# A hybrid decoder step on one core: the delta heads, in pairs before, now in two streams offset by half a pass

## The chip, the core and the metric

The kernel runs on one core of one Trainium2 chip. TensorE (PE) multiplies, VectorE (DVE) and ScalarE (ACT) work on what PE leaves in its accumulation memory (PSUM, the tile `ps`) and on SBUF, GpSimd (POOL) does little here, and SyncE's queue (SP) issues the transfers. Each engine takes its own instructions in the order in which they were written and waits on semaphores for the others. The metric is the device time of one execution in microseconds. TensorE's clock has two levels, 1.2 and 2.4 GHz; the profile gives the granted level as a share, 0.50 or 1.00.

## The reference

A two-layer decoder is run once for a prompt of 256 tokens and for 8 samples of 4 new tokens, 288 columns in all. The first layer mixes a gated delta rule (8 heads of 128 x 128 state) with a gated linear recurrence; the second is a latent attention; both have an MLP. Only the delta rule is touched here:

```python
def _gated_delta(q, k, v, beta, g, s0):
    ...
    gc = jnp.cumsum(chunks(g), axis=-1)
    decay = jnp.exp(jnp.where(tri, gc[..., :, None] - gc[..., None, :], -jnp.inf))
    kb = kc * bc[..., None]
    a = jnp.where(strict, jnp.einsum('nbhcd,nbhsd->nbhcs', kb, kc) * decay, 0.0)
    rhs = jnp.concatenate([vc * bc[..., None], kb * jnp.exp(gc)[..., None]], axis=-1)
    sol = lax.linalg.triangular_solve(a + eye, rhs, left_side=True, lower=True)
    ...
    def step(s, xs):
        v_new = u_i - jnp.einsum('bhcd,bhde->bhce', w_i, s)
        o_i = (jnp.einsum('bhcd,bhde->bhce', q_i * jnp.exp(g_i)[..., None], s)
               + jnp.einsum('bhcs,bhse->bhce', qk_i, v_new))
        s = (s * jnp.exp(g_last)[..., None]
             + jnp.einsum('bhcd,bhce->bhde', k_i * jnp.exp(g_last - g_i)[..., None], v_new))
```

## The kernel before, in words

The kernel takes the 256 prompt tokens of a head as two chunks of 128 and the 32 sample tokens as a third, small one. Per head this is the work, with the names that the rows show. **Keys and rows:** PE transposes k and v (six transposes from the staged copy `qkv`), and spreads two rows of decays and betas over all partitions with two products of eight rows (`rows,ones`). VectorE makes the decay matrices `dec`, copies the betas (`BB`) and scales v (`vb`); ScalarE scales k (`kd`) and takes exponentials (`Eb`, `dec`). **Grams:** PE multiplies k by k and q by k (six products of `qkv`). VectorE makes of them the matrix to be inverted and the attention matrix (`AQ`), and the first step of the inverse (`Bt`, `T`, kept with its transpose in `TT`). **Levels:** the inverse is built in `LEVELS - 1` = 6 levels. In each, PE multiplies AQ by T (I call this q, two products), VectorE masks it (`Qs`), PE multiplies Qs by T both ways (t, four products), and VectorE subtracts (`TT`). Each of the four steps needs the one before. Level 1 also has 32 x 32 products for the samples. **Values and states:** value0 (`vb,TT`), the old samples (`kq,S`: sixteen products of 8 columns with the eight old states `S8`), state1 (`vn,kd`, `AQ,vn`, and a transpose of `XT`), cross1, value1 (`R`, `Rs`), state2, and the new samples (`Vm,kd`: two products of 512 columns, with 32 rows). VectorE scales `S8`, makes `R` and `Rs`, `Vm` (the sample values masked for each of the eight samples), `S2`, the outputs, and adds into S8; then a small copy raises `head_end`.

Each head has its own set of tiles, `m.g[0]` or `m.g[1]`, and its own half of PSUM (four banks each, `b = 4 * x`). A pass takes two heads, one per set; four passes run in a hardware loop (`Fori`). Inside a pass every stage is written for head 0 and then for head 1, on each engine:

```python
        for n in range(1, LEVELS):
            for x, b, g, q, k, v in both:
                pe.wait_ge(m.g_lt, 12 * t + (2 * n + x - 1))
                for c in range(2):
                    last = mm(ps[:, b, 128 * c:128 * c + 128], g.AQ[:, 0, 128 * c:128 * c + 128], g.TT[:, 0, c, :],
```

So the products of one head stand between the dependent steps of the other. A pass begins when `head_end` of the pass before has been raised for its set: ScalarE copies the heads' q, k and v into `g.qkv`, and PE starts on `g_stage`. After the last head ScalarE and PE wait for `head_end` too.

Of the kernel before, what the change touches and what calls it, by code (L numbers as in the profile page):

```python
# [25 lines left out]
ds = bass.ds  # L26
# [164 lines left out]
def semaphores(nc, ctx, m):  # L191
# [4 lines left out]
    def sems(names):  # L196
# [17 lines left out]
    m.gate_act, m.mixh_done, m.mixl_done, m.head_end, m.g_stage, m.g_eb = sems(  # L214
        "gate_act mixh_done mixl_done head_end g_stage g_eb")
# [228 lines left out]
def sync_program(sp, m, a):  # L444
# [101 lines left out]
    def heads(t):  # L546
        for x, g in enumerate(m.g):
            if not isinstance(t, int):
                sp.wait_ge(m.o_s8[x], 16 * t)
                sp.wait_ge(m.o_s2[x], 16 * t)  # L550
            sp.dma_start(g.S8[:], st[:, :, ds(2 * t + x, 1), :].rearrange("k b h v -> k b (h v)")
                         ).then_inc(m.s8_full[x], 16)
        for x, g in enumerate(m.g):
            sp.wait_ge(m.s2_done, 2 * t + (x + 1))
            sp.dma_start(a["gdn_p"][0, 0, ds(2 * t + x, 1), :, :].rearrange("h k v -> (h k) v"), g.S2[:]
                         ).then_inc(m.o_s2[x], 16)
        for x, g in enumerate(m.g):
# [122 lines left out]
def tensor_program(pe, m):  # L680
# [172 lines left out]
    def heads(t):  # L853

        both = [(x, 4 * x, g, g.qkv[:, 0, :], g.qkv[:, 1, :], g.qkv[:, 2, :]) for x, g in enumerate(m.g)]
        for x, b, g, q, k, v in both:
            pe.wait_ge(m.g_stage, 2 * t + (x + 1))

            for d, y in ((0, k), (1, v)):
                for c0, n, c in TOK:  # L860
                    last = tr(ps[0:n, b + d, 128 * c:128 * c + 128], y[:, c0:c0 + n], 128)
            last.then_inc(m.g_tr, 1)
            pe.wait_ge(m.g_row, 2 * t + (x + 1))
            for d in range(2):
# [36 lines left out]

        for x, b, g, q, k, v in both:
            pe.wait_ge(m.g_inv, 2 * t + (x + 1))
            mm(ps[:, b, 0:128], g.TT[:, 1, 0, :], g.vb[:, 0, :], True, True).then_inc(m.g_v0, 1)
        for x, b, g, q, k, v in both:
            pe.wait_ge(m.s8_full[x], 16 * t + 16)
            for s in range(BS):
                last = mm(ps[:, b + 3, 64 + 8 * s:72 + 8 * s], g.S8[:, s, :],
                          g.kq[:, s, :, :].rearrange("p a t -> p (a t)"), True, True)
            last.then_inc(m.g_xs, 1)  # L910
        for x, b, g, q, k, v in both:
            pe.wait_ge(m.g_vn0, 2 * t + (x + 1))
            mm(ps[:, b, 128:256], g.kd[:, 0, :], g.vn[:, 0, :], True, True).then_inc(m.g_s1, 1)
            mm(ps[:, b + 1, 0:128], g.vn[:, 0, :], g.AQ[:, 1, 0:128], True, True)
            pe.wait_ge(m.g_xt, 2 * t + (x + 1))
            tr(ps[0:NS, b + 1, 384:512], g.XT[:], 128).then_inc(m.g_xtr, 1)
        for x, b, g, q, k, v in both:
            pe.wait_ge(m.g_s1c, 2 * t + (x + 1))
            mm(ps[:, b + 2, 0:128], k[:, 128:256], g.S1[:], True, True).then_inc(m.g_x1, 1)
        for x, b, g, q, k, v in both:  # L920
            pe.wait_ge(m.g_rs, 2 * t + (x + 1))
            mm(ps[:, b + 2, 128:256], g.TT[:, 1, 1, :], g.R1[:], True, True).then_inc(m.g_v1, 1)
            mm(ps[0:NS, b + 3, 384:512], g.Ts[0:NS, 1, :], g.Rs[0:NS, :], True, True).then_inc(m.g_vs, 1)
        for x, b, g, q, k, v in both:
            pe.wait_ge(m.g_vn1, 2 * t + (x + 1))
            mm(ps[:, b, 256:384], g.kd[:, 1, :], g.vn[:, 1, :], True, True).then_inc(m.g_s2, 1)
            mm(ps[:, b + 1, 128:256], g.S1[:], g.qe[:, 128:256], True, False)
            mm(ps[:, b + 1, 128:256], g.vn[:, 1, :], g.AQ[:, 1, 128:256], False, True)
            pe.wait_ge(m.g_vns, 2 * t + (x + 1))
            mm(ps[:, b + 1, 256:NT], g.vn[0:NS, 2, :], g.AQ[0:NS, 1, 256:NT], True, True).then_inc(m.g_o, 1)  # L930
        for x, b, g, q, k, v in both:
            pe.wait_ge(m.g_vm, 2 * t + (x + 1))
            for d in range(2):
                last = mm(ps[:, b + 2 + d, :], g.kd[0:NS, 2, :],
                          g.Vm[0:NS, 4 * d:4 * d + 4, :].rearrange("p b v -> p (b v)"), True, True)
            last.then_inc(m.g_ds, 1)
    with pe.Fori(0, HG // 2) as t:
        heads(t)
# [353 lines left out]
def scalar_program(act, m):  # L1292
# [144 lines left out]
    conv3 = m.conv[:].rearrange("p (a h) n -> p a h n", a=3)  # L1437

    def heads(t):
        both = [(x, 4 * x, g) for x, g in enumerate(m.g)]  # L1440
        for x, b, g in both:
            act.wait_ge(m.head_end, 2 * t + (x + 1))
            A(g.qkv[:], conv3[:, :, ds(2 * t + x, 1), :].rearrange("p a h n -> p a (h n)"), ACT.Copy
              ).then_inc(m.g_stage, 1)
        for x, b, g in both:
            act.wait_ge(m.g_row, 2 * t + (x + 1))
            act.wait_ge(m.g_tr, 2 * t + (x + 1))
            for c, n in ((0, 128), (1, 128), (2, NS)):
                last = A(g.kd[0:n, c, :], ps[0:n, b, 128 * c:128 * c + 128], ACT.Copy,
                         scale=g.sc1[0:n, 6 + c:7 + c])  # L1450
            last.then_inc(m.g_kd, 1)
        for x, b, g in both:
            act.wait_ge(m.g_diff, 2 * t + (x + 1))
            A(g.Eb[:], ps[:, b + 2, 0:NT], ACT.Exp).then_inc(m.g_eb, 1)
            A(g.dec[:, 0:SEQ], g.dec[:, 0:SEQ], ACT.Exp)
            A(g.dec[0:NS, SEQ:NT], g.dec[0:NS, SEQ:NT], ACT.Exp).then_inc(m.g_dec, 1)
        for x, b, g in both:
            act.wait_ge(m.g_v0, 2 * t + (x + 1))
            A(g.vn[:, 0, :], ps[:, b, 0:128], ACT.Copy).then_inc(m.g_vn0, 1)
# [883 lines left out]
```

## Time and profile before

| | us |
|---|---|
| median of 3 runs (range) | 3251.92 (3251.34 to 3265.85) |
| the profiled execution | 3249.31 |
| its span, first to last instruction | 3247.3 |
| delta heads, 463.0 to 698.2 of the span | 235.2 |
| PE busy in these | 217.1 |
| VectorE busy in these | 142.0 |
| ScalarE busy in these | 32.2 |

Busy times of the engines overlap, so they don't add up to the span. A PE that is busy may still run at half its clock; the windows therefore have the granted clock beside the busy time. In the timelines a row starts with its start and its length in us, merged rows have a count, and the brackets say how long the engine had been idle and who ended it.

### The profile page before, as it was taken

How to read it: one execution, taken by the hardware profiler on the slowest of the kernel's cores; microseconds unless marked ns; L12 is line 12 of the kernel's file. 1: busy time of each engine (PE TensorE's matmuls, PEld its weight loads, DVE VectorE, ACT ScalarE, POOL GpSimd, SP SyncE). 2: the span in 40 equal slices, each digit the busy share in tenths (PEclk: the TensorE clock that was granted, in tenths of full speed). 3: DMA queues.
4: the chain of work that ended last, by engine and by line, in shares of the span. 5: the costliest groups of instructions: out<-in, count | busy, mean ns of one | idle time of the engine just before them, and what ended most of it. 6: DMA issues, size and time to landing. Idle time of an engine off the chain costs nothing.

```text
span 3247.3 us, 53011 instructions
## 1 busy us (share of the span) xinstructions
PE 3047.1 (94%) x21878; PEld 2889.6 (89%) x21878; DVE 1603.6 (49%) x1713; ACT 1117.0 (34%) x1078; POOL 158.5 (5%) x139
## 2 busy tenths in 40 slices
PE   8999559979999999999999789989999999999998
PEld 7999437759999999999999788549999999999997
DVE  6655345655544444444456555335544444444454
ACT  4433321113433433323334233223433433333334
POOL 4201000001100000000002000002000000000001
PEclk9999857779999999999999899989999999999999
DMA  6555200114555555555544350465555555555542
GB/s 190 158 150 162 79 14 28 55 40 146 161 163 168 163 162 167 168 160 164 167 156 155 99 168 27 117 184 159 164 160 168 166 161 164 168 163 162 166 156 94
DMA packets 455812, 456.40 MB, mean 141 GB/s; under 512 B 22313, under 2 KB 440170, under 8 KB 455613
## 3 DMA queue, kind: packets, MB, share of 16 engines
q1 hardware_dynamic: 455728, 455.23, 46.5%
q8 instruction: 59, 0.97, 0.1%
q14 instruction: 25, 0.20, 0.0%
HBM read 446.97 MB, written 8.22 MB: 140 GB/s over the span
## 4 chain that ended last, share of the span: by engine, by line
PE 88%; DVE 7%; ACT 3%; issue 2%; DMA 0%; SPq 0%; POOL 0%; ACTq 0%; DVEq 0%; POOLq 0%
PE ps L1276 86%; PE ps L1283 2%; ACT Wh L1306 1%; DVE Wl L1669 1%; DVE TT L1957 1%; DVE S L1980 0%; DMA gw<-in_lru_wi 0%; DVE acc L1780 0%; DVE ckT L2171 0%; DVE hT L1698 0%; DVE conv L1863 0%; DVE mx L2183 0%; DVE lm L1836 0%; DVE csrow L1820 0%; DMA xtok<-in_x_prompt 0%
## 5 line engine op out<-in xcount | busy, mean ns | idle before, releaser
L1669 DVE TENSOR_TENSOR Wl<-W,Wh 128x2048 fp32r<-128x2048 f32 (+2 forms) x408 | 909.1, 2230 | 1085.4 <-ACT Wh L1306 1084.8
L1306 ACT ACTIVATE Wh<-W 128x2048 fp32r<-128x2048 f32 (+2 forms) x408 | 758.0, 1860 | 1165.6 <-PE ps L1276 1165.5
L1276 PE MATMUL ps<-Ah,Wh 128*128 128x288 f32 x3344 | 990.6, 296 | 18.0 <-DVE Wl L1669 18.0
L1276 PE MATMUL ps<-Ah,Wl 128*128 128x288 f32 x3344 | 989.3, 296 | 0.0
L1276 PE MATMUL ps<-Al,Wh 128*128 128x288 f32 x3344 | 989.2, 296 | 0.0
L1276 PE MATMUL ps<-Bh,Wh 128*128 128x288 f32 x2704 | 798.6, 295 | 10.4 <-DVE Bl L1998 10.4
L1276 PE MATMUL ps<-Bh,Wl 128*128 128x288 f32 x2704 | 799.2, 296 | 0.0
L1276 PE MATMUL ps<-Bl,Wh 128*128 128x288 f32 x2704 | 799.0, 296 | 0.0
L1276 PEld LDWEIGHTS ps<-Ah,Wh 128*128 128x128 f32 x3344 | 629.0, 188 | 21.0 <-DVE Wl L1669 15.9
L1276 PEld LDWEIGHTS ps<-Al,Wh 128*128 128x128 f32 x3344 | 629.6, 188 | 0.4
L1276 PEld LDWEIGHTS ps<-Ah,Wl 128*128 128x128 f32 x3344 | 629.3, 188 | 0.3
L1276 PEld LDWEIGHTS ps<-Bh,Wh 128*128 128x128 f32 x2704 | 508.6, 188 | 11.4 <-issue 11.2
L1276 PEld LDWEIGHTS ps<-Bl,Wh 128*128 128x128 f32 x2704 | 508.9, 188 | 0.1
L1276 PEld LDWEIGHTS ps<-Bh,Wl 128*128 128x128 f32 x2704 | 508.8, 188 | 0.0
L2256 POOL TENSOR_TENSOR sqt<-hT 128x576 f32 x40 | 49.8, 1244 | 2442.1 <-DVE hT L1698 2429.2
L1512 ACT ACTIVATE usq<-u 128x576 f32<-128x576 f32 x64 | 43.9, 686 | 193.8 <-DVE u L2018 193.8
L2257 POOL TENSOR_TENSOR ssacc<-ssacc,sqt 128x576 f32<-128x576 f32 x40 | 66.1, 1653 | 3.1
L2020 DVE TENSOR_TENSOR Al<-usq,Ah 128x576 f32 (+1 forms) x32 | 24.3, 759 | 54.4 <-ACT Ah L1513 54.4
L2020 DVE TENSOR_TENSOR Bl<-usq,Bh 128x576 f32 (+1 forms) x32 | 24.3, 758 | 54.3 <-ACT Bh L1513 54.3
L1780 DVE SCALAR_TENSOR_TENSOR acc<-pre,par,acc 128x312 f32<-128x312 f32 x96 | 48.0, 541 | 4.3 <-DVE acc L1780 0.2
L2018 DVE SCALAR_TENSOR_TENSOR u<-ps,rB 128x576 f32<-128x576 f32 x64 | 48.1, 751 | 0.0
L1694 DVE SCALAR_TENSOR_TENSOR Bl<-hT,par,Bh x32 | 34.5, 1120 | 21.9 <-ACT Bh L1327 21.9
(405 smaller groups left out, 2337.1 us busy)
## 6 DMA issues: line engine op xcount, KB each, us to landing
W<-in_w_up SPq DMA_DIRECT2D x128, 1024.0 KB, 5.8
W<-in_w_down SPq DMA_DIRECT2D x128, 1024.0 KB, 5.3
W<-in_w_in_a SPq DMA_DIRECT2D x48, 1024.0 KB, 5.4
W<-in_w_ple_gate SPq DMA_DIRECT2D x32, 1024.0 KB, 5.3
W<-in_w_out_a SPq DMA_DIRECT2D x16, 1024.0 KB, 5.3
CK<-in_cache_ckv SPq DMA_DIRECT2D x64, 256.0 KB, 2.6
W<-in_w_o_c SPq DMA_DIRECT2D x16, 1024.0 KB, 5.3
W<-in_w_in_c SPq DMA_DIRECT2D x8, 1024.0 KB, 5.3
```

The lines of the kernel that those rows point to most:

```text
L1276: return m.nc.tensor.matmul(out, w, x, start=start, stop=stop)
L1283: return m.nc.tensor.transpose(out, x, m.ident[0:x.shape[0], 0:x.shape[0]])
L1306: last = A(x, w, ACT.Copy)
L1512: own.after(A(m.usq[:], m.u[:], ACT.Square))
L1669: last = TT(low, w, f(high), SUB)
L1694: last = STT(Xl[:, t, :], m.hT[:, t, :], m.par[:, ds(n * 2 + (gcol + i), 1)], f(Xh[:, t, :]), MUL, SUB)
L1780: last = STT(o, x_w, g, o, MUL, ADD) if w else TS2(o, x_w, g, None, MUL)
L1957: TT(flat, flat, ps[:, b + 2, :], SUB).then_inc(m.g_lt if n < LEVELS - 1 else m.g_inv, 1)
L2018: STT(m.u[:], x, 0.0, over(m.rB[:], 2), MAX, MUL).then_inc(m.u_done, 1)
L2020: TT(Y[1][:, ds(n * 2, 2), :], m.usq[:], f(Y[0][:, ds(n * 2, 2), :]), SUB).then_inc(m.fu_done, 1)
L2256: own.after(G.tensor_tensor(m.sqt[:], x, x, MUL))
L2257: G.tensor_tensor(m.ssacc[:], m.ssacc[:], m.sqt[:], ADD).then_inc(m.ss_done, 1)
```

## The change

The loop over passes is gone; the heads are written out one after the other, still with set h % 2 and its half of PSUM. The levels of one head now alternate with the values and states of the head before it and, in levels 5 and 6, with the keys, rows and grams of the head after it. `qkv` is no longer staged: PE and VectorE read `m.conv` directly, and `keys_rows` waits for `head_end` itself. ScalarE scales v (`vb`) and copies the betas (`BB`), which VectorE did before. SyncE fetches the old states of head h + 2 once those of head h have been written. Of the diff the order on PE and VectorE and ScalarE's new piece stand here; the bodies of the stages keep their instructions but for these.

```diff
+    def keys_rows(h):
+        b, g, q, k, v = head(h)
+        pe.wait_ge(m.head_end, h + 1)
...
+    def levels(h):
+        level_q(h, 1)
+        if h > 0:
+            value0(h - 1)
+        level_t(h, 1)
+        if h > 0:
+            samples_old(h - 1)
+        level_q(h, 2)
+        if h > 0:
+            state1(h - 1)
+        level_t(h, 2)
+        if h > 0:
+            cross1(h - 1)
+        level_q(h, 3)
+        if h > 0:
+            value1(h - 1)
+        level_t(h, 3)
+        if h > 0:
+            state2(h - 1)
+        level_q(h, 4)
+        if h > 0:
+            samples_new(h - 1)
+        level_t(h, 4)
+        level_q(h, 5)
+        if h + 1 < HG:
+            keys_rows(h + 1)
+        level_t(h, 5)
+        if h + 1 < HG:
+            grams(h + 1)
+        level_q(h, 6)
+        level_t(h, 6)
+        if h + 1 < HG:
+            first_t(h + 1)
...
-            A(g.qkv[:], conv3[:, :, ds(2 * t + x, 1), :].rearrange("p a h n -> p a (h n)"), ACT.Copy
-              ).then_inc(m.g_stage, 1)
...
+        for d, y, q in ((0, g.kd, 6), (1, g.vb, 0)):
             for c, n in ((0, 128), (1, 128), (2, NS)):
+                last = A(y[0:n, c, :], ps[0:n, b + d, 128 * c:128 * c + 128], ACT.Copy,
+                         scale=g.sc1[0:n, q + c:q + c + 1])
+        last.then_inc(m.g_kd, 1)
+        act.wait_ge(m.g_bb, h + 1)
+        A(g.BB[:], ps[:, b + 3, 0:NT], ACT.Copy)
...
+    def levels(h):
+        level_q(h, 1)
+        level_t(h, 1)
+        if h > 0:
+            samples_old(h - 1)
+        level_q(h, 2)
+        level_t(h, 2)
+        if h > 0:
+            rests(h - 1)
+        level_q(h, 3)
+        level_t(h, 3)
+        if h > 0:
+            state2(h - 1)
+        level_q(h, 4)
+        if h > 0:
+            outputs(h - 1)
+        level_t(h, 4)
+        if h > 0:
+            samples_new(h - 1)
+        if h + 1 < HG:
+            scalars_rows(h + 1)
+        level_q(h, 5)
+        if h + 1 < HG:
+            decays(h + 1)
+        level_t(h, 5)
+        if h + 1 < HG:
+            decayed_q(h + 1)
+        level_q(h, 6)
+        if h + 1 < HG:
+            matrices(h + 1)
+        level_t(h, 6)
+        if h + 1 < HG:
+            first_t(h + 1)
```

PE's queue at level 2, before. The names ending in 101, 96 and 102 are of set 0, those in 127, 122 and 128 of set 1.

```order
L1276 MATMUL ps<-TT_101,AQ_96 128x128 [waits g_lt]
L1276 MATMUL ps<-TT_101,AQ_96 128x128
L884 REGISTER_ALU
L1276 MATMUL ps<-TT_127,AQ_122 128x128 [waits g_lt]
L1276 MATMUL ps<-TT_127,AQ_122 128x128
L1276 MATMUL ps<-Qs_102,TT_101 128x128 [waits g_qc]
L1276 MATMUL ps<-TT_101,Qs_102 128x128
```

The same place now, for head 1 (set 1) with the values of head 0 (set 0); `kq_109,S_113` are the old samples.

```order
L1349 MATMUL ps<-kq_109,S_113 128x8 [waits s8_full0]
L1349 MATMUL ps<-kq_109,S_113 128x8 x7
L1349 MATMUL ps<-TT_127,AQ_122 128x128 [waits g_lt]
L1349 MATMUL ps<-TT_127,AQ_122 128x128
L1349 MATMUL ps<-vn_104,kd_114 128x128 [waits g_vn0]
L1349 MATMUL ps<-AQ_96,vn_104 128x128
L1356 MATMUL ps<-ident,XT_110 32x128 [waits g_xt]
L1349 MATMUL ps<-Qs_128,TT_127 128x128 [waits g_qc]
```

Between the q and the t of a head stood the other head's q; now state1 of the head before stands there, and its old samples stand ahead of q.

PE's queue at the keys of set 0, before: the start of a pass, behind the staging on ScalarE.

```order
L1283 MATMUL ps<-ident,qkv_93 128x128 [waits g_stage]
L1283 MATMUL ps<-ident,qkv_93 128x128
L1283 MATMUL ps<-ident,qkv_93 32x128
...
L1276 MATMUL ps<-rows_99,ones 128x288 [waits g_row]
L1276 MATMUL ps<-rows_99,ones 128x288
L857 REGISTER_ALU
```

The same keys now, of head 2, between q and t of level 5 of head 1.

```order
L1349 MATMUL ps<-TT_127,AQ_122 128x128 [waits g_lt]
...
L1356 MATMUL ps<-ident,conv 128x128 [waits head_end]
L1356 MATMUL ps<-ident,conv 128x128
L1356 MATMUL ps<-ident,conv 32x128
...
L1349 MATMUL ps<-rows_99,ones 128x288 [waits g_row]
L1349 MATMUL ps<-rows_99,ones 128x288
L1349 MATMUL ps<-Qs_128,TT_127 128x128 [waits g_qc]
```

The keys moved into a level, and t of that level stands behind their waits for `head_end` and `g_row`.

VectorE's queue at levels 4 and 5, before (the levels of two heads and nothing else):

```order
L1949 TENSOR_TENSOR Qs_102<-ps,cst_84 128x256 [waits g_q]
L1946 REGISTER_ALU
L1949 TENSOR_TENSOR Qs_128<-ps,cst_84 128x256 [waits g_q]
L1957 TENSOR_TENSOR TT_101<-TT_101,ps 128x512 [waits g_tb]
L1957 TENSOR_TENSOR TT_127<-TT_127,ps 128x512 [waits g_tb]
```

The same place now, head 1's levels with the end of head 0 and the rows of head 2:

```order
L2067 TENSOR_TENSOR Vm_100<-vn_104,cst_84 32x1024 [waits g_vns]
L2070 SCALAR_TENSOR_TENSOR S_116<-S_105,Eb_97,ps 128x128 [waits g_s2]
L2036 TENSOR_TENSOR Qs_128<-ps,cst_84 128x256 [waits g_q]
L2077 COPY conv<-ps 128x256 [waits g_o]
L2078 TENSOR_TENSOR conv<-ps,oS_111 128x32
L2046 TENSOR_TENSOR TT_127<-TT_127,ps 128x512 [waits g_tb]
L2085 TENSOR_TENSOR S_113<-S_113,ps 128x1024 [waits g_ds]
L2087 COPY sc_112<-scal 128x1 [waits s8_done]
L1985 COPY sc_112<-scal 128x12 [waits head_end]
L1986 TENSOR_SCALAR rows_99<-bg,ident 8x576
```

`Vm` and `S2` now stand ahead of Qs of level 4; the add into S8, the copy that ends head 0 and the rows of head 2 stand ahead of Qs of level 5, which comes next.

## Rows read from the trace of the kernel before

**Rows 1.** Windows, one pass and the section: length, busy us (count) per engine, clock, DMA.
```profile
523.00:581.50 58.50, 54.09 (x289) 42.59 (x290) 35.67 (x95) 8.23 (x27) 0.00 (x0) 0.73 0.14 40
...
463.00:698.20 235.20, 217.08 (x1164) 170.97 (x1164) 141.97 (x383) 32.23 (x107) 0.00 (x0) 0.73 0.11 31
```

**Rows 2.** Windows over the stages of one pass, and one at a fall; columns as before.
```profile
523.00:546.30 23.30, 21.13 (x80) 15.09 (x81) 14.67 (x56) 4.54 (x14) 0.00 (x0) 0.50 0.32 90
546.30:566.80 20.50, 19.11 (x153) 17.42 (x152) 11.75 (x23) 0.83 (x4) 0.00 (x0) 1.00 0.00 0
566.80:573.60 6.80, 6.78 (x31) 6.14 (x31) 3.37 (x6) 0.91 (x6) 0.00 (x0) 0.50 0.00 0
573.60:580.40 6.80, 6.80 (x30) 3.84 (x29) 4.78 (x9) 1.02 (x4) 0.00 (x0) 1.00 0.07 19
580.40:604.30 23.90, 21.34 (x81) 15.13 (x81) 15.25 (x58) 5.10 (x14) 0.00 (x0) 0.50 0.31 88
...
566.50:568.00 1.50, 1.50 (x10) 1.50 (x10) 1.22 (x1) 0.28 (x2) 0.00 (x0) 0.60 0.00 0
```

**Rows 3.** Timeline of PE, then of VectorE, from level 2 on: start, us, what.
```profile
547.92 0.71 PE L1276 MATMUL ps<-TT,AQ 128*128 128x128 f32 x4 [0.26 <-DVE TT L1957]
548.47 0.39 PE L1276 MATMUL ps<-Qs,TT 128*128 128x128 f32 x2
...
551.20 0.71 PE L1276 MATMUL ps<-TT,AQ 128*128 128x128 f32 x4 [0.18 <-DVE TT L1957]
...
548.67 0.42 DVE L1949 TENSOR_TENSOR Qs<-ps,cst 128x256 f32<-128x256 f32 x1 [0.47 <-PE ps L1276]
...
549.56 0.69 DVE L1957 TENSOR_TENSOR TT<-TT,ps 128x512 f32<-128x512 f32 x1 [0.47 <-PE ps L1276]
```

**Rows 4.** Timeline of PE over the same pass, one row per kind of work.
```profile
523.42 1.54 PE L1283 MATMUL ps<-ident,qkv 128*128 128x128 f32 x6 [0.80 <-ACT qkv L1443]
525.32 2.28 PE L1276 MATMUL ps<-rows,ones 8*128 8x288 f32 x4 [0.36 <-DVE rows L1910]
...
531.22 5.67 PE L1276 MATMUL ps<-qkv 128*128 128x128 f32 x24
...
539.88 1.22 PE L1276 MATMUL ps<-TT,AQ 128*128 128x128 f32 x4 [0.38 <-DVE TT L1942]
...
542.67 0.80 PE L1276 MATMUL ps<-Qs,TT 128*128 128x128 f32 x2
...
544.12 0.63 PE L1276 MATMUL ps<-TT,Qs 128*128 128x128 f32 x2
...
564.64 4.86 PE L1276 MATMUL ps<-kq,S 128*128 128x8 f32 x32
...
576.89 3.68 PE L1276 MATMUL ps<-Vm,kd 32*128 32x512 f32 x8
```

**Rows 5.** Timeline of VectorE over the same pass.
```profile
528.69 0.85 DVE L1918 TENSOR_SCALAR vb<-ps,sc 128x128 f32<-128x128 f32 x3
...
534.46 0.42 DVE L1928 TENSOR_TENSOR AQ<-ps,dec 128x256 f32<-128x256 f32 x1
...
535.89 0.17 DVE L1933 TENSOR_TENSOR Bts<-AQ,cst 32x32 f32<-32x32 f32 x1
...
575.38 1.21 DVE L1971 TENSOR_TENSOR Vm<-vn,cst 32x1024 f32<-32x1024 f32 x1
...
578.89 1.22 DVE L1980 TENSOR_TENSOR S<-S,ps 128x1024 f32<-128x1024 f32 x1 [0.48 <-PE ps L1276]
```

**Rows 6.** Timeline of ScalarE over the same pass.
```profile
529.17 0.86 ACT L1449 ACTIVATE kd<-ps,sc 128x128 f32<-128x128 f32 x3 [3.02 <-PE ps L1283]
529.94 0.38 ACT L1454 ACTIVATE Eb<-ps 128x288 f32<-128x288 f32 x1
```

**Rows 7.** Timeline of PE at the start of the section.
```profile
465.90 1.54 PE L1283 MATMUL ps<-ident,qkv 128*128 128x128 f32 x6 [0.74 <-ACT qkv L1443]
...
481.94 1.22 PE L1276 MATMUL ps<-TT,AQ 128*128 128x128 f32 x4 [0.38 <-DVE TT L1942]
```

More of the change, by code:

```diff
@@ L937, in tensor_program, with head @@
-    with pe.Fori(0, HG // 2) as t:
-        heads(t)
+    def head(h):
+        return 4 * (h % 2), m.g[h % 2], m.conv[:, h, :], m.conv[:, HG + h, :], m.conv[:, 2 * HG + h, :]
+    def keys_rows(h):
+        b, g, q, k, v = head(h)
+        pe.wait_ge(m.head_end, h + 1)
+        for d, y in ((0, k), (1, v)):
+            for c0, n, c in TOK:
+                last = tr(ps[0:n, b + d, 128 * c:128 * c + 128], y[:, c0:c0 + n], 128)
+        last.then_inc(m.g_tr, 1)
+        pe.wait_ge(m.g_row, h + 1)
+        for d in range(2):
+            last = mm(ps[:, b + 2 + d, 0:NT], m.ones[0:8, :], g.rows[0:8, 1 - d, :], True, True)
+        last.then_inc(m.g_bb, 1)
@@ L940, in tensor_program @@
+    keys_rows(0)
+    grams(0)
+    first_t(0)
+    for h in range(HG):
+        levels(h)
+    value0(HG - 1)
+    samples_old(HG - 1)
+    state1(HG - 1)
+    cross1(HG - 1)
+    value1(HG - 1)
+    state2(HG - 1)
+    samples_new(HG - 1)
     pe.wait_ge(m.head_end, HG + 2)
@@ L1983, in vector_program, with head, scalars_rows, decays @@
-    own.loop(HG // 2, 6, heads)
+    def head(h):
+        g = m.g[h % 2]
+        return 4 * (h % 2), g, [[g.sc1[:, 3 * q + c:3 * q + c + 1] for c in range(3)] for q in range(4)]
+    def scalars_rows(h):
+        b, g, _ = head(h)
+        dve.wait_ge(m.head_end, h + 1)
+        V.tensor_copy(g.sc1[:], m.scal[:, h, :])
+        TS2(g.rows[0:8, :, :], m.bg[0:8, :, :], m.ident[0:8, h:h + 1], None, MUL).then_inc(m.g_row, 1)
+    def decays(h):
+        b, g, (beta, nbg, kde, gcs) = head(h)
+        dve.wait_ge(m.g_bb, h + 1)
+        for c in range(2):
+            STT(g.dec[:, 128 * c:128 * c + 128], ps[:, b + 2, 128 * c:128 * c + 128], gcs[c], up, SUB, ALU.min)
+        STT(g.dec[0:NS, SEQ:NT], ps[0:NS, b + 2, SEQ:NT], gcs[2][0:NS], up_s, SUB, ALU.min).then_inc(m.g_diff, 1)
@@ L1986, in vector_program @@
+    scalars_rows(0)
+    decays(0)
+    decayed_q(0)
+    matrices(0)
+    first_t(0)
+    for h in range(HG):
+        levels(h)
+    samples_old(HG - 1)
+    rests(HG - 1)
+    state2(HG - 1)
+    outputs(HG - 1)
+    samples_new(HG - 1)
     dve.wait_ge(m.on_sum, BASE["on_sum"] + 1)
```

407 lines of the change are left out of this document (195 added, 212 removed).

## The prediction

> **What bounds the kernel now.** I read the page first, whose row of the granted clock is low in few of its slices only, and then the stretch of the delta heads by windows: from 463 us to the last head's end at 698.1 us, 235 us, 7% of the span, is all that the change touches [rows 1]. One pass (two heads) takes 58.5 us, PE is busy in 54.1 of them, VectorE in 35.7 and ScalarE in 8.2, and the four passes are alike, mean clock 0.73 or 0.74 [rows 1]. So VectorE has 17.8 us of work per head and PE looks like the bound. But the stage windows show that much of PE's time is the low clock: 23.3 us at 0.50 from the keys to the first level, 20.5 us at 1.00 over the other levels, 6.8 at 0.50, 6.8 at 1.00, and 0.50 again [rows 2]. The levels ran at 1.2 GHz at first and at 2.4 GHz once both heads' products alternated without a gap. The clock fell behind the sixteen 8-column products of the two heads' old samples, although PE was busy 1.50 us of 1.50 in the window where it fell, and again behind the 512-column products with 32 rows [rows 2, 4]. So a head costs 29.3 us: roughly half of it at each level.
>
> The chain of one head, read from the timelines at 1.00: q (products of AQ and T) starts at 547.92 and releases Qs on VectorE at 548.67, 0.75; Qs 0.42; t (four products) starts at 548.47 and releases the update TT at 549.56, 1.09; TT 0.69; two hand-overs of 0.05. That is 3.05 us per level for one head alone [rows 3]. Before, two heads share a level in 3.28 us (547.92 to 551.20 on PE): the second head is nearly free. At 0.50, q is 1.22 and t 2.08 [rows 4], and a lone level is 4.6.
>
> **What the change removes.** Per head: ScalarE's copy of q, k and v, for which PE waits at each pass, VectorE's scaling of v (0.85) and its copy of BB (about 0.4, 288 columns) [rows 5]. ScalarE takes these two over: its scaling of kd is 0.86 per three, so v costs the same 0.86 there; BB I price at 0.38, from the Exp of the same 288 columns [rows 5, 6]. VectorE's work per head falls from 17.8 to 16.5 us. The loops go too; their back edges are at most half a microsecond three times, and the trace shows no price for written-out code; I take 0, between a gain of 1.5 us and a loss of as much.
>
> **What it adds, head by head.** A head's six levels now run alone and in the gaps PE does the values of the head before and the keys and grams of the next. If all gaps were filled without delay, a head would take six lone levels, 18.3 us. I walk one head in queue order at 1.00, time 0 at its first q, and count what ends each level late.
> Level 1: Qs waits for the rest of VectorE's first-T work, and the 32x32 products come along: +0.65; TT1 ends at 3.65.
> Level 2: behind t1 stand samples_old (sixteen instructions, about 1.8 at 1.00; the 4.86 for two heads ran partly at 0.50 [rows 4]), so q2 starts at 4.45; VectorE's product of S8 (1.22) waits for them and stands ahead of Qs2. +1.2.
> Level 3: state1, cross1 and value1 fit beside Qs and TT: +0.05.
> Level 4: Vm (1.21) and S2 (0.3) stand ahead of Qs4, and t4 stands behind the two 512-column products, 1.84 a head at 1.00 [rows 4, 5]: +1.75.
> Level 5: the largest new wait. VectorE's add into S8 (1.22) [rows 5], the copy that ends the head and the rows of the next head (0.9) stand ahead of Qs5. On PE keys_rows waits for that head_end, 0.75 idle, and then takes 0.8 for the transposes and 1.1 for the rows (1.54 and 2.28 at 0.50 [rows 4]); t5 is queued behind, and TT5 behind it. +1.95.
> Level 6: grams wait for Eb, which on ScalarE follows six scalings (1.7), BB and the new decays; then they take 1.5 (2.8 a head at 0.50 [rows 4]), and q6 is queued behind them: +1.1. The matrices (1.6 from 534.46 to 536.06 [rows 5]) delay TT6 by another 0.35.
> First T of the next head: 0.5 after TT6.
> Sum at 1.00: 18.3 + 0.65 + 1.2 + 0.05 + 1.75 + 1.95 + 1.45 + 0.5 = 25.9 us.
> The same walk with every PE step at 0.50 is bound by PE nearly throughout: q 6 x 1.05, t 6 x 1.95, grams 2.8, keys and rows 3.8, old samples 3.4, new samples 3.6, the states' and values' products about 6, the rest 1.5, waits 2: 41 us. The ends are 25.9 and 41, against 29.3 before; the clock decides between them.
>
> **The clock that I take.** In the pass shown, and by their mean in the others, it fell behind the old samples, which stood there for two heads in a row, and was back after 6.8 us of the states' and values' products [rows 1, 2]. Now one head's old samples stand between t1 and q2, full products on both sides, and keys and rows between q5 and t5. I take a fall behind the old samples in two heads of three, with the next t and the small products beside it at 0.50 (t +1.0 [rows 3, 4], the rest 0.2), and one behind keys and rows in two of five, with t5 and half the grams at 0.50 (+1.4); together +1.4, with 0.1 for a longer stretch: 27.4 us per head. This is nearer to 25.9 because the fillers of levels 2 to 4 are those states' and values' products, behind which the clock came back, and the grams and levels beside them are full 128-row products too.
> The Trainium skill (TensorE: Matmul & The Clock Gate, section on HAM oscillation) puts the loss of the full clock down to idle gaps of the engine. By that rule the fillers would hold 2.4 GHz for good and a head would take the 25.9 us of the walk. The trace does not agree: PE was busy all 1.50 us of the window in which the clock fell [rows 2]; the measurement decides.
>
> **Ends and sum.** Head 0 starts alone. From its transposes at 465.90 [rows 7]: keys and rows 3.75, decays and Eb 1.25, grams 2.85, matrices 1.65, first T 1.4: q1 at 476.8, where before it was 481.94 [rows 7]. Its levels have no fillers; I take 0.50 as before at that place: four levels 19.1, then q5, keys and rows 4.7, the rest partly at 1.00 8.2: 32.0, to 508.8. Heads 1 to 6: 6 x 27.4 = 164.4, to 673.2. Head 7 has no successor: 16.8 to the end of level 4, then 3.7 and 3.05: 696.8. Behind it its own values, alone: old samples 2.7, state1 1.0, S1 and cross1 0.8, value1 0.9, its copies and state2 1.0, Vm 1.25, new samples 2.7, the last add and copies 1.65: 12.0, to 708.8. Before, the last head ended at 698.1, the end of the section [rows 1]. The sum is 10.7 us more. The DMAs of the old states (512 KB, issued two heads ahead) hide behind a whole head. The profiled execution took 3249.3 us, so 3260.0; the median of the runs shown is 3251.9, 2.6 above it, and I forecast 3261 us. What cannot be told from no change is 0.5%, 16 us.
>
> **Rivals.**
> Mostly low clock (slower). Mechanism: a lone level leaves PE idle behind q and behind t, where the other head's products stood before, and a fall behind the old samples lasts into several levels. For it: with both heads' products side by side, level 1 still ran at 0.50 from 539.88 to 546.3 [rows 2, 4]. Against it: the stretch from state1 to value1 brought the clock back. It decides from 28.3 us per head; half at each end gives 33, +5.6 x 6 on the forecast: 3249.3 + 10.7 + 33.6 + 2.6 = 3296 us.
> The clock stays at 1.00 from head 1 on, because the fillers leave PE no gap over 0.9 us: 25.9 per head, 6 x 1.5 = 9 us below the forecast, and about 1 in the ends: 3251 us, no change. Against it: the fall in full work [rows 2]. This is what the Trainium skill's section named above would make of it.
> The waits that I count are partly hidden (faster). Place: levels 2, 4, 5 and 6, 6.35 us per head, of which half would go if VectorE's long adds and products end beside q rather than ahead of Qs. With the clock at 1.00 a head then takes 22.7: 3251 - 6 x 3.2 = 3232 us. Against it: both engines take their queues in order, and the order puts them ahead.
>
> **Chances.** Forecast 0.50, its own range 3248 to 3274; mostly low clock 0.33; full clock 0.10; hidden waits 0.07. Faster by over 0.5%: the last rival, with a little: 0.08. Slower by over 0.5%: the first rival and the upper end of the forecast: 0.38. The rest, 0.54, is no change. The range 3240 to 3294 leaves out most of the hidden waits and the upper half of the low clock.
>
> **What would show it.** The step sums stand or fall with the distance from one head's first q to the next one's: 25.9 at 1.00 throughout, 27.4 as forecast, 29.3 for none gained, over 30 for the low clock. TT1 to Qs2 and TT4 to Qs5 should be the longest gaps of a head's chain; PE should idle about 0.75 ahead of keys, on the copy that ends the head. Windows over heads 2 to 5 should have a granted clock near 0.85; 0.65 or less would make me wrong on the clock, and lone levels of 3.05 with the gaps at 4 and 5 missing would make me wrong on the walk. Outside 464 to 710 us nothing should move but the shift.

## The result: 1.3% slower

The changed kernel took 3302.8 us, median of four runs (3298.1 to 3306.0), beside 3258.9 us of the kernel before in the same comparison: a ratio of 1.013, 95% interval 1.0099 to 1.0161. The forecast was 3261 us, 42 us less; the rival "mostly low clock" had been put at 3296 us. The kernel before itself takes near 3250, 3258 or 3266 us from one execution to the next, and its profiled one was at the short end (3249.3), so the two traces lie further apart than the medians.

The profiled execution spans 3303.7 us, 56.4 more than that of before, and 55.2 of it lie in the delta heads: the last head ends at 753.3 us, before at 698.1. By windows, first the section, then heads 2 to 4 from each one's first q to the next one's (length, busy us and count of PE, PEld, VectorE, ScalarE and GpSimd, granted clock, DMA share, GB/s):

```profile
463.00:753.30 290.30, 250.69 (x1164) 199.05 (x1164) 132.24 (x352) 35.03 (x131) 0.00 (x0) 0.66 0.09 26
...
545.60:576.70 31.10, 27.34 (x145) 22.03 (x145) 16.15 (x44) 4.11 (x16) 0.00 (x0) 0.79 0.13 37
576.70:610.10 33.40, 29.92 (x145) 23.60 (x145) 16.25 (x44) 4.25 (x16) 0.00 (x0) 0.69 0.12 34
610.10:644.70 34.60, 31.48 (x145) 25.49 (x145) 16.12 (x44) 4.25 (x16) 0.00 (x0) 0.65 0.12 33
```

The section's clock fell from 0.73 [rows 1] to 0.66, and a head takes 31.1, 33.4 and 34.6 us, a cycle of 99.1 us that repeats. Before it was 29.0: half of the 57.94 us from the first q of one pass, 481.94, to that of the next, 539.88 [rows 4, 7]; the 29.3 of the prediction came from a window that was half a microsecond too long. The same 145 matmul records are 27.34 us of PE in one head and 31.48 in another: the head that ran at 0.79 is the short one. PE is busy in nine tenths of each. VectorE's work per head is 16.2 us, below the 16.5 that was worked out.

Cut at the clock's own changes, the cycle reads (columns as above):

```profile
534.50:558.40 23.90, 22.42 (x95) 19.05 (x94) 9.72 (x30) 3.54 (x14) 0.00 (x0) 0.50 0.14 40
558.40:582.30 23.90, 20.31 (x134) 15.56 (x134) 14.46 (x41) 3.88 (x16) 0.00 (x0) 1.00 0.17 48
582.30:592.50 10.20, 9.42 (x39) 7.86 (x37) 4.43 (x9) 0.78 (x3) 0.00 (x0) 0.50 0.00 0
592.50:599.40 6.90, 5.51 (x28) 3.44 (x27) 3.74 (x9) 0.41 (x2) 0.00 (x0) 0.99 0.14 40
599.40:623.30 23.90, 22.42 (x96) 19.17 (x95) 9.98 (x30) 3.29 (x13) 0.00 (x0) 0.50 0.12 36
```

The clock falls in level 5 of heads 1, 3, 4 and 6 and then stays at 0.50 for 23.9 us: the rest of level 5, level 6, and levels 1 and 2 of the next head, until state1's and cross1's products have run beside t2. In heads 3 and 6 it also falls in level 2, behind the old samples, for 10.2 us, through level 3. So 58 of 99 us run at 1.2 GHz. What the two levels do to the chain, on PE, head 2 at 1.00 from q5 on, and head 4 at 0.50 from q1 on (start, us, what, idle before and its releaser):

```profile
566.43 0.71 PE L1349 MATMUL ps<-TT,AQ 128*128 128x128 f32 x4 [0.78 <-DVE TT L2046]
567.75 0.87 PE L1356 MATMUL ps<-ident,conv 128*128 128x128 f32 x6 [0.61 <-DVE sc L2087]
568.55 1.23 PE L1349 MATMUL ps<-rows,ones 8*128 8x288 f32 x4
569.71 0.49 PE L1349 MATMUL ps<-Qs,TT 128*128 128x128 f32 x2
...
571.07 1.71 PE L1349 MATMUL ps<-conv 128*128 128x128 f32 x12 [0.20 <-ACT Eb L1524]
572.71 0.71 PE L1349 MATMUL ps<-TT,AQ 128*128 128x128 f32 x4
...
610.05 1.22 PE L1349 MATMUL ps<-TT,AQ 128*128 128x128 f32 x4 [0.61 <-DVE TT L2023]
...
614.48 3.58 PE L1349 MATMUL ps<-kq,S 128*128 128x8 f32 x16
617.91 1.20 PE L1349 MATMUL ps<-TT,AQ 128*128 128x128 f32 x4
```

At 1.00 level 5 is q5 at 566.43 to q6 at 572.71, 6.28 us, with the keys, rows and grams in it; level 1 at 0.50 is 7.86 us (610.05 to 617.91), where at 1.00 it was 4.62 in heads 3 and 6.

How PE waited over heads 1 to 6, 198.1 us (engine and line, what it waited for: us in all, times, longest):

```profile
PE ps L1349 <- DVE TT L2046: 6.8, 12, 0.8
PE ps L1349 <- DVE Qs L2036: 4.3, 10, 0.5
PE ps L1349 <- DVE TT L2023: 4.2, 7, 0.6
PE ps L1356 <- DVE sc L2087: 3.6, 6, 0.6
```

The wait that I had named as new, for the copy that ends the head (line 2087), is there in every head, 0.6 us long; all waits that PE shows are a tenth of the time, 3.5 us per head. They cannot hold the 5.6 us per head between forecast and result, unless through the clock.

### The profile page after: what moved, and what is told of

Its sections match the earlier page's. It is cut to its first block, busy times and chain, and to the rows that moved or that the text cites. A ratio compares the mean times of both kernels' runs of the same rounds, so it can differ in the third digit from the quotient of the medians.

```text
span 3303.7 us, 52751 instructions
## 1 busy us (share of the span) xinstructions
PE 3083.0 (93%) x21878; PEld 2917.7 (88%) x21878; DVE 1593.6 (48%) x1681; ACT 1120.9 (34%) x1102; POOL 158.6 (5%) x139
## 4 chain that ended last, share of the span: by engine, by line
PE 88%; DVE 7%; ACT 3%; issue 1%; DMA 0%; SPq 0%; POOL 0%; ACTq 0%; DVEq 0%; POOLq 0%
PE ps L1349 86%; PE ps L1356 2%; ACT Wh L1379 1%; DVE Wl L1744 1%; DVE TT L2046 1%; DVE S L2085 0%; DMA gw<-in_lru_wi 0%; DVE acc L1855 0%; DVE Qs L2036 0%; DVE Vm L2067 0%; DVE ckT L2322 0%; DVE hT L1773 0%; DVE Al L1804 0%; DVE conv L1938 0%; DVE mx L2334 0%
## 5 line engine op out<-in xcount | busy, mean ns | idle before, releaser
L1349 PEld LDWEIGHTS ps<-Bh,Wh 128*128 128x128 f32 x2704 | 508.5, 188 | 11.4 <-issue 11.2
L1349 PE MATMUL ps<-Qs,TT 128*128 128x128 f32 x192 | 57.4, 394 | 8.4 <-DVE Qs L2036 8.4
L1349 PEld LDWEIGHTS ps<-Qs,TT 128*128 128x128 f32 x192 | 42.0, 271 | 25.9 <-DVE Qs L2036 15.7
L2046 DVE TENSOR_TENSOR TT<-TT,ps 128x512 f32<-128x512 f32 x48 | 32.8, 684 | 62.4 <-PE ps L1349 62.4
L1349 PE MATMUL ps<-TT,AQ 128*128 128x128 f32 x192 | 47.2, 386 | 16.8 <-DVE TT L2046 11.9
L1349 PEld LDWEIGHTS ps<-TT,AQ 128*128 128x128 f32 x192 | 36.1, 265 | 23.2 <-DVE TT L2046 16.7
```

Of the source, the lines that this page charges most:

```text
L1349: return m.nc.tensor.matmul(out, w, x, start=start, stop=stop)
L2046: TT(flat, flat, ps[:, b + 2, :], SUB).then_inc(m.g_lt if n < LEVELS - 1 else m.g_inv, 1)
```

## The experiments

Two theories stood at the start. By the clock theory the queue order was walked rightly, and the loss is the 1.2 GHz of the lone levels. By the order theory the waits in the queues of VectorE and PE make the 33 us. A third, for one edit: the scalings on ScalarE hold back Eb. "Distance" is the mean of heads 1 to 6 from first q to first q; ratios are to the kernel before, beside which each ran (its median was 3251 to 3258 us). The program has eight products of 8 columns per head for the old samples. The trace shows a product as two matmul records, and where texts here say sixteen they count records; "every fourth" such product is two a head.

**e1_fill_new: hold the clock.** 128x128 products of a constant, that nobody reads, fourteen a head: twelve at PE's waits and two among the old samples. Part of the edit:

```
+    def warm(h, n):
+        for _ in range(n):
+            mm(ps[:, 4 * (h % 2) + 1, 384:512], m.ident[:], m.ident[:], True, True)
...
         level_q(h, 5)
+        warm(h, 3)
         if h + 1 < HG:
             keys_rows(h + 1)
         level_t(h, 5)
+        warm(h, 1)
```

> The changed kernel with full 128x128 products of a constant, read by nobody, put into the stretches where TensorE waits: 11 a head behind q1, q4, q5, t5, q6, t6 and the first T, one behind every fourth 8-column product, and 42 before the first head's levels. Clock theory: the heads' first q lie 33.0 us apart on average because levels 5, 6, 1 and 2 run at 1.2 GHz; with the granted clock held at 1.00 they lie about 27.7 apart (27.3 from the levels of the changed trace that ran at 1.00, 0.4 for the filler products), head 0 falls from 33.3 to some 22, and the time falls from 3303 to about 3258. Order theory (the waits of VectorE's and TensorE's queues make the 33 us, the clock only little): the fillers are extra work, the distance stays at 33 or more and the time is 3305 to 3320.

3254.8 us, ratio 1.0002 (0.9986 to 1.0019). Heads 1 to 6 by one window, then head 3 by itself:

```profile
497.52:660.62 163.10, 152.78 (x1033) 122.36 (x1033) 96.94 (x259) 24.60 (x96) 0.00 (x0) 0.99 0.14 42
...
551.50:578.50 27.00, 25.23 (x173) 20.13 (x172) 16.13 (x44) 4.10 (x16) 0.00 (x0) 1.00 0.14 42
```

163.1 / 6 = 27.2 us instead of 33.0, with more work on PE and every wait of the order still in place. The clock theory holds: 5.8 us per head are the low clock's, and in the total the loss against before is gone, with fillers ahead of the heads and in head 0 as well. Head 0 fell from 33.3 to 23.4 us.

**e2_scale_vector: the scaling back on VectorE**, in the new order:

```
-        for d, y, q in ((0, g.kd, 6), (1, g.vb, 0)):
...
-        A(g.BB[:], ps[:, b + 3, 0:NT], ACT.Copy)
...
+        V.tensor_copy(g.BB[:], ps[:, b + 3, 0:NT]).then_inc(m.g_diff, 1)
+        for c, n in ((0, 128), (1, 128), (2, NS)):
+            TS2(g.vb[0:n, c, :], ps[0:n, b + 1, 128 * c:128 * c + 128], beta[c][0:n], None, MUL)
```

> The changed kernel with the scaling of v and the copy of BB back on VectorE (behind the decays, between Qs5 and TT5). Clock theory: Eb comes 1.2 us sooner on ScalarE and TT5 up to 1.2 us later; the low clock stays; distances 32.5 to 34, time 3296 to 3315. Scaling theory (the six scalings on ScalarE hold back Eb and the grams, and with them the level behind): the distance falls by 1 to 2 us, to 31 to 32, and the time to 3285 to 3295.

3301.9 us, ratio 1.0140 (1.0101 to 1.0178): the change's own time. Two of its heads, one that ran at 1.00 and one that did not:

```profile
541.50:568.60 27.10, 22.04 (x144) 16.88 (x144) 17.14 (x48) 3.06 (x12) 0.00 (x0) 1.00 0.15 42
600.50:635.20 34.70, 31.55 (x145) 25.49 (x145) 17.34 (x48) 3.06 (x12) 0.00 (x0) 0.65 0.12 33
```

The distance was 31.9, which the scaling theory had asked for, but the time was not; and the heads, with the same instructions and no filler, differ by their clock, 27.1 against 34.7 us, not by ScalarE's work. The scaling costs nothing that these runs can tell.

**e3_pairs_rest: the old order with the rest of the change**, that is no copy of q, k and v, the scaling on ScalarE, PE's and VectorE's loops written out (ScalarE's and SyncE's loops and the times at which the old states are fetched stay as before):

```
-            pe.wait_ge(m.g_stage, 2 * t + (x + 1))
+            pe.wait_ge(m.head_end, 2 * t + (x + 1))
...
-    with pe.Fori(0, HG // 2) as t:
+    for t in range(HG // 2):
```

> The old order with two heads side by side, but with the rest of the change: no copy of q, k and v, scaling of v and copy of BB on ScalarE, TensorE's, VectorE's loops over the passes written out. Clock theory (the offset alone costs): passes 56.5 to 58.5 us, time 3244 to 3259, that is no change against before or a little less. Rival (the rest costs too, by ScalarE's longer chain ahead of Eb or by written-out code): passes of 60 us or more, 3265 or more.

3256.2 us, ratio 1.0008 (0.9992 to 1.0023). Its first three passes:

```profile
483.44:546.74 63.30, 59.98 (x289) 45.40 (x289) 32.95 (x88) 8.36 (x32) 0.00 (x0) 0.66 0.13 36
546.74:604.59 57.85, 54.40 (x288) 42.40 (x288) 32.87 (x88) 8.37 (x32) 0.00 (x0) 0.74 0.14 39
604.59:661.29 56.70, 53.64 (x288) 41.92 (x288) 32.87 (x88) 8.37 (x32) 0.00 (x0) 0.74 0.14 40
```

So the rest of the change, as far as this run has it, costs nothing, and the new order is what costs; that it is this order and not every offset shows in e8_plain below. One pass took 63.3 us with the same instructions, at 0.66: the clock's falls move in the old order too.

**e4_fill_old: fillers in the old order**, 36 a pass, in its thin stretches as well as in its waits. One of the places:

```
             for d in range(2):
                 last = mm(ps[:, b + 2 + d, :], g.kd[0:NS, 2, :], ...
+                warm(b, 1)
```

> The kernel before with full products of a constant, read by nobody, in the stretches of a pass that ran at 1.2 GHz: 30 behind the last sums ahead of the heads, and in each pass some 40 around keys, rows, grams, first T, old samples and new samples. Clock theory: the granted clock stays at or near 1.00, a pass falls from 58.5 to about 50 us and the time from 3259 to about 3220. Order theory: the stretches that ran at 1.2 GHz wait for VectorE and ScalarE anyway, passes stay at 57 to 61 us, and the time at 3250 to 3270.

3264.2 us, ratio 1.0033 (1.0019 to 1.0047): slower, against the clock theory's 3220; the time lies in the order theory's range, and the passes, 60.7 to 64.9 us, at its upper end or above it. A pass, and the stretch in it that still ran low:

```profile
543.40:608.30 64.90, 63.50 (x361) 51.28 (x361) 35.55 (x96) 7.88 (x26) 0.00 (x0) 0.79 0.12 34
...
581.60:602.10 20.50, 20.50 (x65) 14.03 (x64) 9.24 (x30) 5.11 (x14) 0.00 (x0) 0.50 0.37 102
```

The clock rose from 0.74 to 0.79 only, and PE is now busy in 63.5 of 64.9 us: the fillers add work to an engine that has hardly a wait left. The clock was not held, so the run does not decide between the two theories for the old order, and what that order would take at 1.00 stays open.

**e5_fill_keys and e6_fill_old_samples: which fall costs.** The fillers of one place only, three behind q5 and one behind t5, or one behind q1 and two among the old samples (three a head, not five):

```
         level_q(h, 5)
+        warm(h, 3)
```

```
                       g.kq[:, s, :, :].rearrange("p a t -> p (a t)"), True, True)
+            if s % 4 == 3:
+                warm(h + 1, 1)
```

> The changed kernel with four filler products a head only, three behind q5 (ahead of the wait for the end of the head before) and one behind t5. Clock theory: the fall in level 5, which two heads of three have and which keeps four levels at 1.2 GHz, goes once the clock is up; the fall behind the old samples, with its 10 us, may then come in every head. Distances 28 to 31 instead of 33.0, time 3270 to 3290. If only one of the two falls mattered, or the fillers could not hold it: 33 and 3300 or more.

> The changed kernel with five filler products a head only, one behind q1 and one behind every fourth 8-column product of the old samples. Clock theory: the fall in level 2 (one head of three) goes, the fall in level 5 stays, and levels 1 and 2 after it come back to 2.4 GHz a little sooner: distances 31 to 33, time 3285 to 3305; a larger gain would say that the old samples start most of the low stretches.

e5: 3271.5 us, ratio 1.0045 (1.0024 to 1.0065). e6: 3314.7 us, ratio 1.0169 (1.0128 to 1.0209). Heads 1 to 6 of each, and for e6 a high stretch and the low one behind it:

```profile
508.83:684.55 175.72, 154.99 (x912) 123.17 (x912) 96.85 (x259) 24.64 (x96) 0.00 (x0) 0.87 0.14 39
```

```profile
512.79:717.90 205.11, 186.60 (x901) 150.58 (x901) 97.12 (x259) 25.29 (x96) 0.00 (x0) 0.69 0.12 33
590.10:596.90 6.80, 6.17 (x34) 4.09 (x33) 4.24 (x10) 0.55 (x2) 0.00 (x0) 1.00 0.04 12
596.90:627.70 30.80, 28.58 (x119) 24.19 (x118) 12.37 (x35) 3.69 (x14) 0.00 (x0) 0.50 0.12 35
```

Four fillers at the keys bring 29.3 us per head, as the clock theory had it. From head 1 on the fall of level 5 is gone, and every head has one at the old samples instead, 6.8 us long in five of six. So the fall of level 5, with the four slow levels behind it, is most of the loss, and the one at the old samples is part of the rest. Fillers at the old samples alone make it worse, 34.2: levels 1 and 2 of head 2, which came in at 1.00, stayed there, but the fall then came in level 4, behind the new samples' products (in head 3 at 596.90), and the low stretch is 30.8 us instead of 23.9, with fillers in it. This missed the expectation of a small gain.

**e7_split_old: the old samples in halves**, one behind q1 and one behind t1, and VectorE's product of S8 behind Qs2:

```
             value0(h - 1)
+            samples_old(h - 1, 0)
         level_t(h, 1)
         if h > 0:
-            samples_old(h - 1)
+            samples_old(h - 1, 1)
```

> The changed kernel with the sixteen 8-column products cut into two halves, one behind q1 and one behind t1 (VectorE's product of S8 then behind Qs2), no filler. Order theory (the old samples' 1.2 us ahead of Qs2 cost): 1 us less per head at either clock, 3290 to 3297. Clock theory: full products on both sides of each half keep the clock up in levels 1 and 2, but the fall in level 5 stays, so 31.5 to 33 per head, 3285 to 3300: little from this edit alone under either.

3280.8 us, ratio 1.0069 (1.0043 to 1.0095), more gain than either theory gave. Heads 1 to 6:

```profile
509.55:689.10 179.55, 157.95 (x864) 126.19 (x864) 96.77 (x259) 24.90 (x96) 0.00 (x0) 0.81 0.13 38
```

29.9 us, 3.1 less than the change's, at 0.81 instead of 0.71. One head ran wholly at 1.00 and took 25.8 us, where the change's order takes 26.8 (worked out below). So the order itself gives 1.0 us, as the order theory had it, and the clock the rest.

**e8_plain and e11_plain_again: another order, no filler.** The halves of e7, the new samples' two products behind q4 and t4; the next head's rows into the two banks that are free first, behind q5, its keys behind t5, its grams in halves behind q6 and t6. Part of the edit:

```
         level_q(h, 5)
         if h + 1 < HG:
-            keys_rows(h + 1)
+            rows(h + 1)
         level_t(h, 5)
         if h + 1 < HG:
-            grams(h + 1)
+            keys(h + 1)
         level_q(h, 6)
+        if h + 1 < HG:
+            grams(h + 1, 0)
```

> Another order of the same two streams, no filler: the old samples in halves behind q1 and t1; the new samples' two products behind q4 and t4; the rows of the next head go into the two PSUM banks that the head before has left first, behind q5, its keys behind t5, its grams in halves behind q6 and t6; VectorE's Vm ahead of q4's end, its S8 add ahead of Qs5 as before, its copy of rows beside t4. TensorE's work per head at 1.00 adds up to 22.8 us. Clock theory: work that dense holds the clock, a head takes 24 to 25 instead of 33.0 and the time is 3235 to 3255. Order theory (the waits are moved, not removed): 30 or more per head, 3280 or more.

> e8_plain on the same chip as e10_fill_thin, for the comparison of the two. Both theories: 3233 to 3242 as in its first run, with one short fall in most heads. If where its falls lie hangs on chance from run to run, a wider spread, up to 3250.

3237.5 us, ratio 0.9940 (0.9917 to 0.9962), and again 3238.8, 0.9946 (0.9926 to 0.9966): faster than both kernels, as the clock theory had it. Heads 1 to 6; then levels 1 and 2 of head 3; a fall behind the rows; and head 4 by itself:

```profile
507.43:651.65 144.22, 135.00 (x865) 107.67 (x865) 97.36 (x259) 25.42 (x96) 0.00 (x0) 0.94 0.17 47
555.95:563.34 7.39, 6.83 (x56) 6.08 (x56) 4.42 (x12) 0.84 (x4) 0.00 (x0) 1.00 0.02 5
572.60:576.00 3.40, 3.37 (x16) 3.13 (x16) 1.95 (x7) 1.24 (x4) 0.00 (x0) 0.50 0.54 154
580.12:603.13 23.01, 21.37 (x145) 16.68 (x145) 16.24 (x44) 4.24 (x16) 0.00 (x0) 1.00 0.17 49
```

The distance is 24.0 us. A fall now lasts 3.4 us, and head 4 has none: 23.0. Why it is so short is not shown. Full products stand behind it, but in the changed kernel the end of t5, the grams and q6 of head 4 kept PE busy in 3.40 of 3.40 us at 0.50, and the clock stayed there until 657.39:

```profile
636.90:640.30 3.40, 3.40 (x17) 2.82 (x17) 1.32 (x4) 0.00 (x0) 0.00 (x0) 0.50 0.49 139
```

The order of the change and this one are the same two streams with the same work; they differ by 9.0 us per head, of which 3.8 are the order's (23.0 against 26.8 at 1.00) and the rest the clock's. Which part of the edit gives them was told apart for the halves alone (e7).

**e9_fill and e10_fill_thin: fillers in that order.** 30 ahead of the heads, 14 around head 0's preparation, ten at the end, in e9 two behind the first q; and two a head behind the rows (e9), or six a head in the thin stretches (e10):

```
             rows(h + 1)
+            warm(h, 2)
```

```
             samples_new(h - 1, 1)
+            warm(h, 2)
```

> The other order of e8_plain with filler products only where TensorE waits: 30 behind the last sums ahead of the heads, 14 around the first head's preparation, two behind the first q, two a head behind the rows (level 5, where e8_plain's clock fell for 3.4 us in five of seven heads), and two at five places of the last head's values. Clock theory: heads stay at 1.00 and lie 23.0 apart (head 4 of e8_plain, which had no fall), that is 1.2 less in five heads; head 0 falls from 30.7 to about 20 and starts some 3 us sooner; the end gains 1 to 3: 3237 less 18 to 22, 3215 to 3222. Rival (fillers cost as much as the clock gives back, as in e4_fill_old): 3232 to 3245.

> As e9_fill, but with the fillers of a head inside the stretches of thin products (8 columns, 32 rows or 8 rows): one behind each half of the old samples, one behind the first and two behind the second product of the new samples, one behind the rows; six a head, 1.3 us of TensorE's work at 1.00, of which some 0.5 lies in waits. If the clock falls behind thin products, it now stays at 1.00: heads 23.8 to 24.2 apart, head 0 about 22, time 3222 to 3230. If fillers move the falls about rather than remove them, as two behind the rows did in e9_fill: distances of 26 and more and 3240 to 3255.

e9: 3248.9 us, ratio 0.9973 (0.9957 to 0.9989). e10: 3243.4 us, ratio 0.9960 (0.9942 to 0.9977). Both are faster than before. e9 is 11.4 us slower than e8_plain, which ran on another chip; e10 is 4.6 us slower than e11_plain_again on the same chip, but their intervals overlap. Of e9 heads 1 to 6, levels 1 and 2 of head 2, and head 0; of e10 heads 1 to 6:

```profile
501.96:662.72 160.76, 151.80 (x889) 125.14 (x889) 97.43 (x259) 25.34 (x96) 0.00 (x0) 0.84 0.15 42
529.37:539.63 10.26, 9.70 (x55) 9.00 (x55) 4.43 (x12) 0.84 (x4) 0.00 (x0) 0.67 0.01 2
480.22:501.96 21.74, 16.15 (x112) 12.90 (x111) 11.58 (x35) 2.84 (x10) 0.00 (x0) 1.00 0.00 1
```

```profile
507.51:664.35 156.84, 147.12 (x936) 119.60 (x937) 97.44 (x259) 25.33 (x96) 0.00 (x0) 0.91 0.16 44
```

In e9 head 0 came to 21.7 us, near the 20 expected, but the falls of the later heads went from level 5 to levels 5 and 1: levels 1 and 2, with the instructions of e8_plain, took 10.26 us at 0.67 instead of 7.39 at 1.00, and the time lies above both of the ranges given. In e10 the falls of level 5 were gone, and four heads of six had one of 6.8 us in levels 1 and 2, though a filler stood behind each half of the thin products there. Distances 26.8 and 26.1. Fillers moved the falls about, as e10's rival had it; that thin products alone bring the falls was not borne out, and what decides where they lie stays open.

## Why the prediction was wrong

**The section's sum, term by term.** First q of head 0: 476.8 forecast, 477.66 measured. Head 0: 32.0 forecast, 33.3 measured. Heads 1 to 6: 164.4 forecast, 198.1 measured. Head 7 and its values: 35.6 forecast, 44.2 measured. The end: 708.8 forecast, 753.3 measured. Three quarters of the 44.5 us are the six middle heads. The last head's 8.6 us are of the same kind: its first two levels and, from 732.4 on, all its values ran at 0.50:

```profile
732.40:753.30 20.90, 16.91 (x58) 12.07 (x56) 7.08 (x12) 1.39 (x6) 0.00 (x0) 0.50 0.09 24
```

**The walk held, to 0.9 us a head.** It gave 25.9 us at 1.00. By level at 1.00, walk against measured: level 1 to q2 4.45, 4.62; level 2 3.50, 3.74; level 3 3.10, 3.35; level 4 4.80, 4.82; levels 5 and 6 with the first T 10.0, 10.26. Measured, that is 26.8. Level 2 is read in head 2 of e2_scale_vector, the one head with no filler that ran it at 1.00 in this order, and whose edit leaves level 2 alone:

```profile
546.08:549.81 3.73, 2.63 (x21) 2.15 (x20) 2.30 (x4) 0.56 (x3) 0.00 (x0) 1.00 0.00 0
```

In e1 a head took 27.0, since the two fillers among the old samples make level 1 0.53 us longer and level 2 0.31 shorter. The two longest gaps of the chain are the two that were named: TT1 to Qs2, 2.2 us in head 3, for VectorE's product of S8, and TT4 to Qs5, 1.9 us in head 2, with three small VectorE instructions after the S8 add:

```profile
579.74 0.67 DVE L2046 TENSOR_TENSOR TT<-TT,ps 128x512 f32<-128x512 f32 x1
581.49 1.23 DVE L2053 TENSOR_TENSOR S<-S,Eb 128x1024 f32<-128x1024 f32 x1 [1.08 <-PE ps L1349]
582.63 0.42 DVE L2036 TENSOR_TENSOR Qs<-ps,cst 128x256 f32<-128x256 f32 x1
```

```profile
565.68 0.69 DVE L2046 TENSOR_TENSOR TT<-TT,ps 128x512 f32<-128x512 f32 x1 [2.14 <-PE ps L1349]
566.29 1.21 DVE L2085 TENSOR_TENSOR S<-S,ps 128x1024 f32<-128x1024 f32 x1
...
568.24 0.41 DVE L2036 TENSOR_TENSOR Qs<-ps,cst 128x256 f32<-128x256 f32 x1
```

PE idled 0.61 us ahead of the keys, where 0.75 was said. The removed copies, the scaling on ScalarE and the written-out loops, taken at nearly nothing, showed no cost (e2, e3).

**The step that failed** is "The clock that I take": "a fall behind the old samples in two heads of three, with the next t and the small products beside it at 0.50", "and one behind keys and rows in two of five, with t5 and half the grams at 0.50", "together +1.4". How often was too little for the keys (four of six heads) and too much for the old samples (two of six). How long was wrong: I let a fall last one step, and the one at the keys lasted 23.9 us, four levels, the one at the old samples 10.2. The clock's term was not +1.4 us per head, or 1.5 with the longer stretch, but 33.0 less 26.8, 6.2 us. Of the 5.6 us that a head took more than forecast, 4.7 are this term and 0.9 the walk. One reading of before was off too: the clock had fallen not behind the old samples but 2 us into them, at 566.8, and they ran from 564.64 to 569.50 [rows 2, 4].

The reason that I gave for the small number was that full products stand between and beside the thin ones and bring the clock back. The trace of before had shown the other thing, and I had the rows: the clock was low from the keys to the first level for 23.3 us and came back only where two heads' products stood side by side [rows 2]. In the new order lone levels at 1.2 GHz did not bring it back in levels 6 and 1, though PE was busy in nine tenths of them, 10.57 of 11.70 us from q6's end in head 3 to q2 in head 4:

```profile
606.20:617.90 11.70, 10.57 (x48) 9.30 (x48) 5.15 (x18) 0.28 (x1) 0.00 (x0) 0.50 0.00 0
```

It came back a level later, at 623.25, when state1's and cross1's products had run beside t2. That these brought it back is not shown: in heads 3 and 6 t2 and cross1's products ran at 0.50 behind the fall of level 2, and the clock came back only in level 4. Before, one such low stretch served two heads; the change has one in two heads of three, and the slow part is no longer shared by a pair of heads.

**The rivals.** "Mostly low clock" had the distance (33) and the time (3296 against 3302.8), and its point of decision, 28.3 us per head, was passed. That the time came so near is in part luck: "half at each end" stood on no row, and 58 of 99 us ran low. Its mechanism was right in the lone levels and wrong in the place: the fall that costs most stands in level 5, not behind the old samples (e5 against e6). "The clock stays at 1.00" gave 3251, and e1, which made it nearly so, took 3254.8. This too is near by errors that cancel: e1's six heads took 163.1 us where that rival had 155.4, and its head 0, which ran at 1.00 behind fillers, took 23.4 where the prediction had 32.0. The rule that the rival rested on (the Trainium skill, TensorE: Matmul & The Clock Gate, section on HAM oscillation) puts the loss of the full clock down to idle gaps. At best it fits one of the two falls here: ahead of the one in level 5 PE was busy in 2.11 of 3.50 us, ahead of the one in level 2 in all of 3.40:

```profile
595.90:599.40 3.50, 2.11 (x13) 1.58 (x13) 2.88 (x6) 0.41 (x2) 0.00 (x0) 0.99 0.18 55
578.90:582.30 3.40, 3.40 (x33) 3.20 (x32) 1.62 (x3) 0.33 (x3) 0.00 (x0) 1.00 0.00 0
```

"Waits partly hidden" did not happen: at 1.00 no level was shorter than the walk.

**Chances and range.** 0.33 on the rival that came true, and a range that ended at 3294, in the middle of it: the upper half of a case with a third of the chance was left outside. The forecast's own sum, 3260.0 and 2.6, is 3262.6 and not the 3261 that was put down.

## What to carry to other kernels

When a change spreads products that stood side by side over a longer chain, price the chain at both levels of the clock, and take from the trace how long the low level lasts once it has come, not only where it comes: the low stretches were 6.2 us of a head's 33.0 here. A chain that is short at 1.00 (26.8 us) can be the longer one as it runs (33.0, against 29.0 before), so a run with the clock held by products that nobody reads, where they do hold it, tells the two apart before anything is rearranged. What paid in the end was another order: the old samples' products in halves between full ones (e7), and with them the new samples' split and the next head's preparation started in the banks that are free first (e8, not told apart). Fillers paid in the waits of the change's order (e1, e5), and not among its old samples alone (e6) or in the orders that left PE fewer waits (e4, e9, e10).

## What was not expected of the hardware

The same instructions ran at different levels from head to head and from kernel to kernel: the change's heads repeat in threes (31.1, 33.4, 34.6 us), the old order's pass took 63.3, 57.9 and 56.7 us in one execution of e3_pairs_rest, and levels 1 and 2 of e8_plain took 7.39 us at 1.00, of e9_fill 10.26 at 0.67. More full products in the queue did not always mean a higher clock: e9's two a head left 0.84, where e8_plain without them had 0.94. e10's fillers among the thin products left 0.91. The runs do not settle what sets this.
